# First loads of an eight-core recurrence kernel through one queue in order of need

**Profiler page.** One profiled execution on the slowest core, in us unless ns is written; L12 is line 12 of the kernel. 1 busy time (PEld: TensorE's weight loads), 2 busy tenths in 40 slices (PEclk: granted clock), 3 DMA queues, 4 the chain that ended last, 5 costly groups with the idle time before them and its releaser, 6 DMA issues.

```text
span 851.0 us, 14616 instructions; the slowest of 8 cores (843.8 to 851.0 us)
## 1 busy us (share of the span) xinstructions
PE 690.8 (81%) x4536; PEld 393.7 (46%) x4536; DVE 479.4 (56%) x801; ACT 521.5 (61%) x891; POOL 263.6 (31%) x307
## 2 busy tenths in 40 slices
PE   1039767868785889979989798999999999988794
PEld 0025443435443456445534445464655565543342
DVE  1235458458466786661246669435755665573397
ACT  3647948778875957644431446246766765665486
POOL 8001233424333435221125120132344234303164
PEclk9999978879897999876967788899999999997798
DMA  8999921631543150330335955861562754415234
GB/s 165 275 148 101 106 36 29 62 57 31 86 54 63 31 76 17 66 63 2 50 63 133 239 170 209 121 66 44 82 65 53 119 82 35 97 39 183 77 125 173
DMA packets 109722, 78.51 MB, mean 92 GB/s; under 512 B 50216, under 2 KB 102084, under 8 KB 109648
## 3 DMA queue, kind: packets, MB, share of 16 engines
q0 software_dynamic: 74048, 33.87, 34.0%
q1 hardware_dynamic: 35600, 43.72, 15.9%
HBM read 89.42 MB, written 22.02 MB: 131 GB/s over the span
## 4 chain that ended last, share of the span: by engine, by line
PE 59%; DVE 12%; ACT 10%; issue 10%; DMA 6%; POOL 1%; another core or an unknown queue 1%; DVEq 0%; ACTq 0%; SPq 0%; POOLq 0%
PE P L778 14%; DMA mem<-ada_w 5%; PE P L951 5%; PE S L778 3%; PE Y L778 2%; PE O L778 2%; PE O L916 2%; PE P L916 2%; PE X L778 1%; PE O L1042 1%; PE Y L1008 1%; DVE mem L1658 1%; PE P L794 1%; PE S L916 1%; DVE mem L1653 1%
## 5 line engine op out<-in xcount | busy, mean ns | idle before, releaser
L778 PE MATMUL P<-hT,mem 128*128 128x512 bf16 x744 | 177.2, 387 | 11.9 <-ACT mem L1291 6.9
L778 PEld LDWEIGHTS P<-hT,mem 128*128 128x128 bf16 x744 | 72.7, 100 | 97.4 <-issue 23.7
L1941 POOL TENSOR_TENSOR mem<-mem 128x512 bf16<-128x512 f32 x24 | 27.7, 1156 | 146.0 <-ACT mem L1330 146.0
L1909 POOL TENSOR_TENSOR ogT<-ogT,mem 128x512 bf16<-128x512 bf16 x24 | 31.1, 1295 | 75.7 <-ACT mem L1253 73.8
L1138 ACT ACTIVATE mem<-mem 128x1024 bf16<-128x1024 f32 x30 | 31.7, 1057 | 37.1 <-DVE mem L1643 26.1
L1550 DVE TENSOR_TENSOR_SCAN mem<-consts_sb,mem 128x516 f32<-128x516 f32 x36 | 50.2, 1395 | 3.7
L1851 POOL TENSOR_TENSOR xe<-mem,zero 128x8 f32<-128x8 f32 x36 | 11.1, 311 | 119.3 <-DVE mem L1550 107.7
L951 PE MATMUL P<-mem,hT 128*128 128x256 bf16 x384 | 45.4, 273 | 0.2 <-DVE mem L1687 0.2
L1684 DVE TENSOR_TENSOR mem<-P,mem 128x512 bf16<-128x512 f32 x32 | 21.9, 684 | 41.8 <-PE P L778 41.8
L1896 POOL TENSOR_TENSOR mem<-mem,ge 128x512 bf16<-128x512 f32 x24 | 25.3, 1054 | 58.7 <-DVE mem L1604 57.3
L778 PE MATMUL S<-hT,mem 128*128 128x512 bf16 x144 | 43.3, 458 | 0.0
(11 more groups left out here) (370 smaller groups left out, 1743.9 us busy)
## 6 DMA issues: line engine op xcount, KB each, us to landing
mem<-ada_w POOLq DMA_DIRECT2D x12, 1024.0 KB, 15.3
mem<-x SPq DMA_DIRECT2D x24, 512.0 KB, 11.9
y<-mem SPq DMA_DIRECT2D x15, 512.0 KB, 2.9
mem<-w_in_odd POOLq DMA_DIRECT2D x24, 256.0 KB, 7.1
mem<-w_in_even POOLq DMA_DIRECT2D x21, 256.0 KB, 9.7
st_r<-mem SPq DMA_DIRECT2D x16, 256.0 KB, 3.3
mem<-w_in_even POOLq DMA_DIRECT2D x6, 512.0 KB, 9.4
hT<-y SPq DMA_DIRECT2D x6, 512.0 KB, 9.0
```

What stands on the lines that cost most here:

```text
L778: mm = eng.matmul(bank[:, :], lhsT=W[:, kc, c0:c0 + 128], rhs=hT[:, kc, tok0:tok0 + 512], start=kc == 0, stop=kc == 7)
L1909: eng.tensor_tensor(out=og, in0=og, in1=rr[Ra.index(e) % 2], op=ALU.mult).then_inc(*g_r.up(e))
L1941: eng.tensor_tensor(out=rs1, in0=r1, in1=sg1[:, p * 512:(p + 1) * 512], op=ALU.mult).then_inc(*g_w.up((h, p)))
```

**Starting point.**

| | before |
|---|---|
| median of 3 runs | 852.47 us (851.17 to 853.81) |
| the profiled execution | 852.97 us, span 851.0 us on its slowest core |
| busy: TensorE / VectorE / ScalarE / GpSimd | 690.8 / 479.4 / 521.5 / 263.6 us |
| mean granted TensorE clock, per core | 0.896 to 0.908 |
| TensorE's wait for `ada_w` (line 729) | 39.6 us |
| one square of a block of x on ScalarE (line 1138) | 1,057 ns |
| software queue, whole span | 74048 packets, 33.87 MB, 34.0% of 16 engines |
| hardware queue, whole span | 35600 packets, 43.72 MB, 15.9% of 16 engines |

**Reference program.**

```python
for l in range(DEPTH):                       # DEPTH = 2, D_MODEL = 1024
    sh, sc, g = split(silu(cond) @ ada_w[l] + ada_b[l], 3)     # ada_w[l]: 1024 x 3072
    h = rms_norm(x, norm_w[l]) * (1.0 + sc) + sh
    if l % 2 == 0:    # HGRN2 (4 heads) and GLA (4 heads): input projection 1024 -> 4128, gates,
        out = even_mixer(h, ...)   # a chunked scan in each direction, group norm, silu gate, out projection
    else:             # retention, 8 heads: input projection 1024 -> 4096, scans, norm, gate, projection
        out = odd_mixer(h, ...)
    x = x + g * out
y = rms_norm(x, final_norm_w)
```

**Patch.** The host lays every large weight out so that one load is 128 long rows (16 KB of float32 each for `ada_w`, where a row was 2 KB), and each load is one instruction where some were three or four. x comes in three loads of 2 MB, through GpSimd's queue; that queue now carries, in this order: x of quad 2, x of quad 0, the four groups of `ada_w`, the first projection weights, the first value weights, x of quad 1, the second projection and value weights, the small `Wl`, and then the tables of GpSimd's `setup()`. The norms of quads 2 and 0 stay ahead of the plan, with one logarithm and one exponential per quad instead of per block. The norm of quad 1 and the 24 feature tiles are steps of the plan (`s`, `e`, `c`, `h`) and share its eight PSUM banks, so that projections of quad 2 can stand ahead of feature tiles of quad 1. The tiles of x move to other addresses in SBUF, with the waits that this needs.

```diff
-        add("-", ("H", q), 9.0 * i)
+        late = q == QORD[2]
+        if late:
+            add("-", ("x", q), 9.0)
+            for j in range(4):
+                add("ACT", ("s", 4 * q + j), 1.05, at("-", ("x", q)))
+            add("ACT", ("e", q), 0.5, *[at("ACT", ("s", 4 * q + j)) for j in range(4)])
+            for j in range(4):
+                add("DVE", ("c", 4 * q + j), 0.75, at("ACT", ("e", q)))
+        for kc in range(8):
+            side = "ACT" if kc % 2 == 0 else "DVE"
+            add("PE", ("h", q, kc), 0.5, *[at("DVE", ("c", 4 * q + j)) for j in range(4) if late])
+            add(side, ("h", q, kc), 0.8, at("PE", ("h", q, kc)))
+            take("bank", 8, ("PE", ("h", q, kc)), (side, ("h", q, kc)))
+    for what, us in ((("W", 1), 16.0), (("V", 0), 3.0), (("V", 1), 19.0), (("U",), 21.0)):
...
-            add("POOL", ("W", n), 3.7, *[at("PE", u) for u in units0(n - 2) if u[0] not in "lyz"])
+            add("POOL", ("W", n), 1.0, *[at("PE", u) for u in units0(n - 2) if u[0] not in "lyz"])
...
-    ada_w_d = din("ada_w", [2, D, 3 * D])
+    ada_w_d = din("ada_w", [2, 6, 128, 4096])
     ada_b_d = din("ada_b", [2, 3 * D])
-    w_in_e_d = din("w_in_even", [1, D, 4128])
+    w_h0_d = din("w_h0", [6, 128, 4096])
+    w_v0_d = din("w_v0", [4, 128, 2048])
+    w_low_d = din("w_low", [128, 1024])
...
-        x_sb = at(85056, NB * D).rearrange("p (b n) -> p b n", n=D)
-        xn0 = [at(61504 + 2048 * i, D, BF16) for i in range(8)]
+        x0 = [at(o + 4096 * i, D) for o in (103488, 86112, 49152) for i in range(4)]
+        xq = [at(o, 4 * D).rearrange("p (b n) -> p b n", n=D) for o in (103488, 86112, 49152)]
+        xn0 = [at(o, D, BF16) for o in [124992 + 2048 * i for i in range(5)] + [142400, 144448, 146496] + [65536 + 2048 * i for i in range(4)]]
         ada0 = [at(o, 4096, BF16).rearrange("p (k n) -> p k n", n=512) for o in (RAW, RAW + 8192, RAW + 16384, 136256)]
         stageA = at(77888, 128)
         stageB = at(77888 + 512, 128)[0:32, :]
-        sqj = at(78912, D, BF16)
...
+            def square_x(b):
+
+                act.wait_ge(*ld_x[b // 4].end())
+                if b not in first_blocks:
+                    act.wait_ge(*p_m0.end())
+                eng.activation(out=xn0[b], in_=x0[b], func=AF.Square, accum_out=stat[:, b:b + 1]).then_inc(*a_sx.up(b))
+
+            def root_x(q):
+                own, out = stat[:, 4 * q:4 * q + 4], stat[:, 12 + 4 * q:16 + 4 * q]
+                act.wait_ge(*a_sx.at([b for b in a_sx.pos if b // 4 == q][-1]))
+                eng.activation(out=out, in_=own, func=AF.Ln, scale=1.0 / D, bias=eps_ap).then_inc(*a_rx.up((q, "ln")))
+                act.wait_ge(*a_rx.at((q, "ln")))
+                eng.activation(out=out, in_=out, func=AF.Exp, scale=-0.5).then_inc(*a_rx.up((q, "r")))
+
             def norm0():
                 act.wait_ge(*p_set.at("B"))
-                for b in nblk[0]:
-                    act.wait_ge(*ld_x[b].end())
-                    norm_stat(0, b, x_sb[:, b, :], sqj, a_n, (0, b))
+                for q in QORD[:2]:
+                    for j in range(4):
+                        square_x(4 * q + j)
+                    root_x(q)
...
+            def normed_x(b):
+                dve.wait_ge(*a_rx.at((b // 4, "r")))
+                eng.tensor_scalar(out=xn0[b], in0=x0[b], scalar1=stat[:, 12 + b:13 + b], scalar2=None, op0=ALU.mult).then_inc(*d_n.up((0, b)))
+
+            def normed0(e):
+                normed_x(e[1])
...
             def load_m0(cg):
-                eng.dma_start(out=ada0[cg], in_=w_view(ada_w_d[0])[:, :, cg * 512:(cg + 1) * 512]).then_inc(*ld_m0[cg].up("a"))
+                eng.dma_start(out=flat(ada0[cg]), in_=ada_w_d[0, cg]).then_inc(*ld_m0[cg].up("a"))
 
             def load_m1(la, cg):
                 W = Wm1 if (la, cg) in ((1, 4), (1, 5)) else Wm
-                eng.dma_start(out=W, in_=w_view(ada_w_d[la])[:, :, cg * 512:(cg + 1) * 512]).then_inc(*ld_m1.up((la, cg)))
+                eng.dma_start(out=flat(W), in_=ada_w_d[la, cg]).then_inc(*ld_m1.up((la, cg)))
+
+            def load_x(q):
+                eng.dma_start(out=xq[q], in_=x_d[512 * q:512 * (q + 1), :].rearrange("(b p) n -> p b n", p=128)).then_inc(*ld_x[q].up("x"))
 
             def load_h0(n):
                 if n >= 2:
                     pool.wait_ge(*p_u0.at(last0([u for u in units0(n - 2) if u[0] not in "lyz"])))
-                for j, (place, c0, ncol) in enumerate(cols0(n)):
-                    eng.dma_start(out=Wh[n % 2][:, :, place:place + ncol], in_=w_view(w_in_e_d[0])[:, :, c0:c0 + ncol]).then_inc(*ld_h0[n % 2].up((n, j)))
+                eng.dma_start(out=flat(Wh[n % 2]), in_=w_h0_d[n]).then_inc(*ld_h0[n % 2].up(n))
...
+            load_x(QORD[0])
+            load_x(QORD[1])
             for cg in range(4):
                 load_m0(cg)
-            setup()
             load_h0(0)
             load_v0(0)
+            load_x(QORD[2])
             load_h0(1)
             load_v0(1)
-            eng.dma_start(out=Wl, in_=w_view(w_in_e_d[0])[:, :, 4000:4128]).then_inc(*ld_l.up("l"))
+            eng.dma_start(out=flat(Wl), in_=w_low_d).then_inc(*ld_l.up("l"))
+            setup()
...
-            for b in nblk[0]:
-                eng.dma_start(out=x_sb[:, b, :], in_=x_d[b * 128:(b + 1) * 128, :]).then_inc(*ld_x[b].up("x"))
-            sp.wait_ge(*d_n.at((0, nblk[0][-1])))
+            sp.wait_ge(*d_n.at((0, 4 * QORD[1] + 3)))
...
+    rows = lambda w: np.ascontiguousarray(w.reshape(8, 128, -1).transpose(1, 0, 2)).reshape(128, -1)
+    cut = lambda w, n, size: np.stack([rows(w[:, i * size:(i + 1) * size]) for i in range(n)])
+    ada, w0, w1 = f32(ada_w), f32(w_in_even)[0], f32(w_in_odd)[0]
+    w_h0 = np.stack([rows(np.concatenate([w0[:, c0:c0 + ncol] for _, c0, ncol in cols0(n)], axis=1)) for n in range(6)])
```

More of the change, by code:

```diff
@@ L123, in plan0, with features @@
     for i, q in enumerate(QORD):
-        add("-", ("H", q), 9.0 * i)
+        late = q == QORD[2]
[12 more added lines that the diff above has]
+    for what, us in ((("W", 1), 16.0), (("V", 0), 3.0), (("V", 1), 19.0), (("U",), 21.0)):
+        add("-", what, us)
+    def features(q):
+        return [at("ACT" if kc % 2 == 0 else "DVE", ("h", q, kc)) for kc in range(8)]
     for n in range(6):
@@ L127, in plan0 @@
         if n >= 2:
-            add("POOL", ("W", n), 3.7, *[at("PE", u) for u in units0(n - 2) if u[0] not in "lyz"])
+            add("POOL", ("W", n), 1.0, *[at("PE", u) for u in units0(n - 2) if u[0] not in "lyz"])
         for u in own:
             k, q = u[0], u[2]
-            deps = [at("-", ("H", q))]
-            if n >= 2 and k not in "lyz":
-                deps.append(at("POOL", ("W", n), 12.0))
+            deps = features(q) if k not in "yz" else []
+            if n and k not in "lyz":
+                deps.append(at("POOL", ("W", n), 12.0) if n >= 2 else at("-", ("W", 1)))
+            if k == "l":
+                deps.append(at("-", ("U",)))
             if k in "yz":
@@ L149, in plan0 @@
                     m = n - 2 if n < 4 else 2 + half if n == 4 else 4
-                    before = [at("DVE", ("O", m, q, half if n == 5 else 0))] if n >= 2 else []
+                    before = [at("DVE", ("O", m, q, half if n == 5 else 0))] if n >= 2 else [at("PE", ("h", 0, kc)) for kc in range(8)] if n else []
                 add("DVE", u, 0.7, at("ACT", u), *before)
@@ L164, in plan0 @@
                 before = [at("PE", ("O", m, q, 0)) for m in (2, 3) for q in range(3)]
-            add("PE", u, 1.9, at("-", ("H", i // 2)), at("POOL", ("V", g), 10.0) if g >= 2 else None, *early(before))
+            if g == 1:
+                before = [at("PE", ("h", 1, kc)) for kc in range(8)]
+            add("PE", u, 1.9, at("POOL", ("V", g), 10.0) if g >= 2 else at("-", ("V", g)), *(features(i // 2) + early(before)))
             add("ACT", u, 0.6, at("PE", u), *before)
@@ L169, in plan0 @@
     for i, (la, cg) in enumerate(ADA):
[L170 to L173, removed]
+        own = [at("PE", ("m",) + ADA[i - 1])] if i else [at("DVE", ("c", 4 * QORD[2] + j)) for j in range(4)]
+        add("POOL", ("Z", la, cg), 1.0, at("DVE", ("M", min(i, 4), 2, 0)), at("PE", ("z", 5, 1)) if la == 0 else None, *own)
+        alls = [x for q in QORD for x in features(q)] if not i else []
+        add("PE", ("m", la, cg), 2.3 if la else 2.0, at("POOL", ("Z", la, cg), 14.0), None if la else (("-", ("G",)), -1.5), *early(alls))
+        add("DVE", ("m", la, cg), 0.3 if la else 0.7, at("PE", ("m", la, cg)), None if la else at("-", ("G",)), *alls)
         take("bank", 8, ("PE", ("m", la, cg)), ("DVE", ("m", la, cg)))
@@ L223, in plan0 @@
                 old = at("PE", ("R", p - 1, q, s)) if p and s in subs(p - 1) else None
-                add("PE", ("O",) + e, 1.0, (("DVE", ("g", p, q, s)), -1.5), old,
+                add("PE", ("O",) + e, 1.0, (("DVE", ("g", p, q, s)), -1.5), old, *[at("PE", ("h", q_, kc)) for q_ in (0, 1) for kc in range(8)],
```

(67 more changed lines are left out.)

61 lines of the change are left out of this document (33 added, 28 removed).

**Outcome.** New time over old: 0.9898, so faster.

The kernel after takes 843.46 us (median, 841.13 to 846.51) against 852.11 us: ratio 0.9898, 95% interval 0.9863 to 0.9934, so 8.7 us less. In the profiled executions the slowest core has a span of 841.5 us (core 3) against 851.0 us.

A forecast was written before the change was run, and what follows sets the result against it. The prediction took the first 70 us to be bound by loads. From 852.5 us it took 17 for the earlier first projection and added 3.5 given back: 839 us, range 829 to 848.

The forecast's parts named there:

- The start: First projection, predicted to begin near 52 us, not 69: 17 us on the path.
- 3.0 us per MB of x and 7.2 us per MB of weights: Loads ahead of the first modulation: 4 MB of x and 4 MB of `ada_w`, 12 + 29 = 41 us.
- `ada_w` end near 45 us: Modulation weights `ada_w`, on which the chain stood until 49.3 us, claimed to end near 45 us.
- That 7: Between the end of `ada_w` and the first projection: 1 MB of projection weights, 7 us more.
- The give-back: Layer 0 between projections: feature tiles of quad 1 and ScalarE's added steps cost 3 to 4 us.
- ScalarE's added work: Four squares of 1.06 us, a table change and four evictions, where ScalarE was already busy 18.7 of 20 us.
- the new order of layer 0 shifts the time by a few us either way: Rest of the kernel keeps its work; a new order of layer 0 may shift it a few us either way.
- shorter later loads hardly matter: Later loads of projection weights get shorter, but the chain hardly stands on them; no size given.
- longer rows may make a megabyte cheaper: Weight loads at the start: at 6 us per MB the first projection would begin near 46 us; not shown by rows.
- The strongest other side: Layer 0: ScalarE's added steps precede first gates, spoiling later waits, `ada_w` no sooner; about 857 us; chance of slower 0.05.

**Why the prediction was right, and which terms were off.**

**The main cause.** The kernel became 8.7 us faster, 852.1 to 843.5 us, because its first projection starts at 53.9 us instead of 69.0, 15.1 us sooner. 7.4 of them are the modulation weights `ada_w` (through TensorE at 48.7 us instead of 56.1) and 7.7 that the first projection no longer waits for all 24 feature tiles. 5.6 us came back after it: the rest of the slowest core's span grew from 782.0 to 787.6 us. With the load of x of quad 1 taken away, the rest was 783.6 us, so about 4 of the 5.6 us are ScalarE's wait of 4.65 us for that load. Averaged over the eight cores the wait is all of it: from the first projection to the last store of final states, near 300 us, the kernel before took 240.9 us and the kernel after 245.8, but 240.7 without that load and 240.8 with x in a queue of its own, where nothing waits for quad 1. That feature tiles and norms now run among the projections costs nothing that shows there, at most 1.6 us on the slowest core.

**The start, predicted at 52 us, was right to 2 us, with errors that partly cancel.** The forecast took 3.0 us per MB of x and 7.2 us per MB of weights, and had `ada_w` end near 45 us. It landed at 47.6 us. The two first quads, 4 MB, were there at 22.5 us instead of 15.5: the first landed at 14.5 us, behind a start that the sum left out, the second 8.0 us later, 4.0 us per MB. The groups of `ada_w` then came 6.5 to 6.7 us apart, cheaper than 7.2. The first projection started 6.3 us after the last of them where 7 was said. That 7 was the price of rows of 2 KB, and the old projection weights had rows of 512 bytes: in those they took 9.3 us, so it was the long rows, which the sum had left out, that made this term right.

**The give-back, predicted at 3 to 4 us, was the term mis-sized: it measured 5.6 us, and for another reason.** The forecast counted ScalarE's added work, four squares of 1.06 us, a table change and evictions, and not the time at which x of quad 1 arrives. That load stands behind 3 MB of other reads, 1.5 MB as written, and landed at 63.2 us, while ScalarE's fixed program had reached it at 58.7. An engine whose program is fixed stops there with all that stands behind it, ready or not: a gate that TensorE had finished, and through its bank TensorE itself, 6.2 us. With the planner's arrival of that load set from 9 to 15 us and no other edit (the planner then orders layer 0 anew), the wait was gone and the kernel took 837.8 us; the added work, priced at 3 to 4 us, was in there and didn't show. So the forecast priced the work, which was nearly free, and put the wait, which cost 4 to 5 us, at nothing; that the two sums lie 2 us apart is luck. The misses, 2 us at the start and 2 us in the give-back, make up 4.0 of the 4.5 us between 839 and 843.5.

**The forecast left open that the new order of layer 0 shifts the time by a few us either way; it did not.** The same plan with x in a queue of its own, started at 80.7 us, needed 783.3 us from there, against 782.0 in the old order with all feature tiles done before. The old order with the new loads needed 777.8 us, but most of the 4 us that it is ahead of 782.0 lies behind the last store of final states (534.7 us from there on average over the cores, against 538.3 before), and the kernel after, with the same loads, gains nothing there (538.1); what it comes from stays open. So the forecast's remark that shorter later loads hardly matter can't be called shown or refuted. TensorE's idle time misleads here: up to 100 us it was idle as long as before (55.5 us against 54.8), and from 100 to 350 us 13 us less. That is the same work in another place: from the first projection to the first store of final states the kernel before took 32.7 us and the new plan 42.1 (in the run with x in its own queue, which has no wait for quad 1), but to the fourth group of these stores 186.2 and 185.0 us: what the feature tiles and norms take from the first scans comes back at the later ones.

**That longer rows may make a megabyte cheaper was left out of the sum. For `ada_w` that was nearly right, for the projection weights it was wrong.** With the old rows but the new order and plan the kernel took 852.4 us, ratio 1.0002 to the kernel before: all of the gain hangs on them too. Rows of 2 KB cost little against rows of 16 KB: groups of `ada_w` 6.9 us apart against 6.5, averaged over the eight cores. Rows of 512 bytes, 256 as written, cost much: the 1 MB of the first projection's weights took 9.3 us instead of 6.1, on average over the cores 11.1 instead of 6.6. On average the first projection moved by 6.3 us and the end by 5.9. The Trainium skill gives, in "DMA: Bandwidth & Descriptors", section "Specifications", 512 bytes as the least transfer for full rate; the trace agrees if the written side counts, 1 KB for `ada_w` and 256 bytes for the slow rows; by the side that is read, the slow rows have just those 512 bytes.

**The strongest other side, 857 us through a spoiled order with no earlier `ada_w`, did not come, but parts of the change alone do land there.** With the loads alone the kernel took 859.6 us, since ScalarE's norms of all blocks stand before the first modulation and waited 28.0 us for the last x. With long rows and the plan but x in its own queue it took 864.1 us, since the first two quads of x landed at 59.5 and 67.4 us. So the queue order and the long rows gain nothing without the plan, and the plan nothing without either of them. The plan alone, with the old loads and the old rows, was not run.

**What to carry to other kernels.**

A plan with fixed durations is only as good as the arrival times it is told. After a change to the loads, read from the trace when each one lands and put that number in; here it was one constant and worth 5.7 us, two thirds of what the change itself had brought. Move a load back in the queue only together with the work that no longer needs it, and look for the program that stands in line for it: it is often an engine that nobody counts as the bottleneck. Between two engines' waits, ask which one the chain of scans hangs on: here 6.2 us of TensorE idle behind a late gate went with 4 to 5 us of time, and 10.3 us of TensorE idle behind an early one with none that shows: the first scan ran at 76.0 us in the one kernel and at 62.6 us in the other. And look at what stands first in a queue: small tables ahead of a large load hold it up if another queue has long rows.

**What the runs showed of the hardware that was not expected.**

- Two busy queues were served packet for packet, whatever the size of the packets: 571 to 573 in 25 us, 213 to 213 in 10 us when one side's were of 8 KB and the other's of 64 bytes and less, 218 to 217 when they were of 4 and 8 KB against 4 KB. So a queue of short packets gets few bytes beside one of long packets: a table of 2 KB in 128 packets, issued 7 us into the kernel, landed at 37.8 us instead of 16.9. With weights in packets of 1 KB beside x in packets of 4 KB, x got 5.12 MB and the weights 1.57 MB in 25 us. Making the rows of one queue longer slowed the other: x of the first quad landed at 59.5 us instead of 26.1.
- For loads that turn float32 into bfloat16, rows of 2 KB in memory ran nearly as fast as rows of 16 KB (`ada_w` at 6.9 us per MB written against 6.5, means of eight cores), rows of 512 bytes at about two thirds of the rate (9.3 us against 6.1 for 1 MB on the slowest cores, 11.1 against 6.6 on average).
